# Hybrid attention layer on eight cores: tokens first, norm row spread by matmuls, identity made on chip, window and compressed keys merged, new order

## The chip, the cores and the metric

One Trainium2 chip, all 8 cores, one program on each. The time is the device time of the slowest core in microseconds. Each core computes 128 of the 1,024 output rows and holds what it needs for them by itself; the cores exchange nothing.

## The reference

The input is `x` (1, 1024, 1024) in fp32, with the weights of one layer. Cut to what matters:

```python
xn = rmsnorm(x, norm_g)                      # x * rsqrt(mean(x*x) + 1e-6) * g
proj = einsum('bsd,dc->bsc', xn, w_in)       # 5912 columns: q, kv, gates, z, qkv of the dilated branch, merge gates
# NSA branch, 8 heads, 2 groups: softmax over compressed blocks, over selected blocks (here all 16), over a window of 512
o_nsa = (g_cmp * o_c + g_slc * o_s + g_win * o_w) * silu(z_n)
# dilated branch, 8 heads: three patterns (128,1) (512,4) (2048,16), merged by their log-sum-exp
o_dil = dilated(q, k, v) * silu(z_d)
merged = sigmoid(m0) * (o_nsa @ w_br_nsa) + sigmoid(m1) * (o_dil @ w_br_dil)
out = rmsnorm(x + merged @ w_out, final_g)
```

## The kernel before, in words

**Precision.** Every product of the projections is made of three fp32r matmuls: each operand is cut into a high part (a rounded copy, by ScalarE) and a low part (the rest, by VectorE), and `three` (L535 to L538) adds high x high, high x low and low x high. So each weight chunk of 512 KB needs a `Wh` (L789) and a `Wl` (L959) ahead of its first use.

**Tokens.** The host rotates the tokens so that the core's own tile is the last of eight; they are taken in the order 7, 3, 4, 5, 6, 0, 1, 2 (`TILE_ORDER`, L50), so "tile 1" below is the second in this order. For each: `SQ` (ScalarE, L861: square sum, then a root), `NM` (VectorE, L1071: a reciprocal, then `xn = x * r * norm_gb` at L1079), `XT` (eight 128x128 transposes by TensorE at L548, then `xh` by ScalarE at L882 and `xl` by VectorE at L1092). There are three buffers for `x` and two for `xn`; SP loads tile n from n = 3 on when `xn` of tile n - 3 is done. `norm_gb` is `norm_g` repeated on 128 partitions, loaded by one DMA on ScalarE's queue (L869). The identity comes by a DMA on POOL's queue (L499).

**Units.** `VN7` and so on are value projections of a tile, `Q0` the NSA queries (its second half carries the gate matmuls), `Kslc`, `Kwin`, `K0` to `K3` keys, `Ck`, `Cv` with `CH` and `CO` the compression of keys and values, `V0.*`, `V1.*` values of the dilated branch, `Z`, `MG` gates, `BR` and `WO` the output projections. `:0` and `:1` are their parts, `E` evicts the next unit.

**Heads.** There are 24 attention items: 0 to 7 slc (1,024 keys), 8 to 15 wc (640 window keys and 64 compressed ones), 16 to 23 dil. For item i: `S` scores by TensorE (L692, L693) and on VectorE the mask table added and the maximum (L1125), `X` the exponential (ScalarE, L908), `N` the scaling (L1144 or L914), `T` transposes (L705, L707) with high and low parts (L921, L1150), `PV` the weighing (L734). A wc head has six score matmuls: window keys in 512 and 128 columns, compressed keys in 64, each against `qa` and `qb`. Its weighing has five matmuls with `v_win` and one with `v_cmp`, which has only 64 partitions. The mask table has one buffer, loaded by POOL for each kind: `tab_slc` (L505, with `wg`, `w2`, `pos` and seven small loads around it, L502 to L511), `tab_wc` (L523) when the maxima of item 7 are done, `tab_dil` (L527).

**Order.** All engines follow one list of words, `ORDER` (L123 to L153), written out by hand as a text: each engine walks it and issues its own part of each word. What stands ahead on an engine's list is issued first, whatever waits behind it. SP issues tokens and weight chunks in one line (L484 to L491); a chunk waits until the low cut of the chunk that had its place before is done. Behind the last unit that needs the tokens (`V1.3`) chunks also go into the tokens' own place (`over_h`, `over_l`).

Of the kernel before, what the change touches and what calls it, by code (L numbers as in the profile page):

```python
# [18 lines left out]
P = 128  # L19
# [77 lines left out]
def unit_names():  # L97
# [26 lines left out]
SQ0 NM0 SQ1 NM1 Wh Wl XT0 SQ2 NM2 XT1 VN7:0 Wh SQ3 Wl SQ4 NM3 NM4 XT2 VN3:0 VN3:1 SQ5 VN7:1 E Wh E NM5 XT3 Wh XT4 VN4:0 VN4:1  # L124
    GW VN5:0 E SQ6 VN5:1 Wl Wl NM6 E XT5 Q0:0 Wh SQ7 Wl NM7 XT6 VN6:0 VN6:1 E Wh Wl XT7 Q0:1 Wh Wl E Kslc.0:0 Kslc.0:1 Kslc.1:0
    E QT0 Kslc.1:1 QE0 VT:0 E VT:1 Wh Wh Wl
S0 E VTT Ck.0:0 Wl X0 N0 VTE Ck.0:1 T0
S1 Ck.1:0 Wh L0 X1 Ck.1:1 N1 T1 E Wl
S2 PV0 Kwin.0:0 X2 L1 Kwin.0:1 N2 PV1 E Wh Wh E
S3 T2 CHk:0 CHk:1 Kwin.1:0 Wl X3 L2 Kwin.1:1 N3 E Wl E  # L130
S4 T3 PV2 Cv.0:0 Cv.0:1 L3 X4 N4 O1 PV3 E T4
# [125 lines left out]
def read_schedule():  # L257
# [24 lines left out]
def program(nc, x, norm_g, final_g, w_chunks, w_gate, w1_in, w2_in, pos_in, ident_in, tab_slc_in, tab_dil_in, tab_wc_in,  # L282
# [6 lines left out]
    with top:  # L289
# [28 lines left out]
        def kv_set(n):  # L318
# [22 lines left out]
        kwa, kwb, kca, kcb, (v_win, v_cmp, pos) = wc_set[0:2], wc_set[2:4], wc_set[4:6], wc_set[6:8], wc_set[8:]  # L341
# [24 lines left out]
        s_const, s_ident, s_gpos, s_tab, s_aug, s_w1, s_w2 = (sem(n) for n in ("s_const", "s_ident", "s_gpos", "s_tab", "s_aug", "s_w1", "s_w2"))  # L366
        s_aug1, s_slope, s_tail = sem("s_aug1"), sem("s_slope"), sem("s_tail")
# [106 lines left out]
        with block:  # L474
            @block.sync
            def _(sp):
# [7 lines left out]
                for n, t in enumerate(TILE_ORDER):  # L484
                    if n >= 3:
                        sp.wait_ge(s_xn, n - 2)
                    sp.dma_start(xt[n % 3][:, :], x_v[t]).then_inc(s_x[n % 3], 16)
                    if n in (1, 3, 4, 5):
                        load_chunk((1, 3, 4, 5).index(n))
                for c in range(RING, len(CHUNKS)):  # L490
# [7 lines left out]
            def _(pool):  # L498
                pool.dma_start(ident[:, :], ident_in).then_inc(s_ident, 16)  # L499
# [34 lines left out]
            def _(pe):  # L534
# [5 lines left out]
                def turn_tile(n):  # L540

                    if n == 0:
                        pe.wait_ge(s_ident, 16)
# [731 lines left out]
```

## Time and profile before

| | us |
|---|---|
| median of 3 runs (328.4 to 328.96) | 328.79 |
| the profiled execution | 327.97 |
| its span, from the first to the last instruction | 326.4 |
| spans of the eight cores | 323.4 to 326.4 |
| TensorE busy (matmul) | 304.3, 93% |
| VectorE busy | 233.0, 71% |
| ScalarE busy | 207.3, 64% |
| GpSimd busy | 10.7, 3% |

| group of instructions (core 7) | count | mean, us |
|---|---|---|
| L959 VectorE low cut of a chunk, 128x1024 | 48 | 1.218 |
| L789 ScalarE high cut of a chunk, 128x1024 | 48 | 1.054 |
| L1092 VectorE `xl`, 128x1024 | 8 | 1.216 |
| L882 ScalarE `xh`, 128x1024 | 8 | 1.024 |
| L1079 VectorE `xn`, 128x1024 | 8 | 1.284 |
| L864 ScalarE square sum, 128x1024, and its read | 8 | 1.022 + 0.187 |
| L867 ScalarE root, 128x1 | 8 | 0.294 |
| L734 TensorE with `v_win`, 128 partitions, 256 columns | 40 | 0.292 |
| L734 TensorE with `v_cmp`, 64 partitions, 256 columns | 8 | 0.379 |
| L707 TensorE transpose of 64 columns | 8 | 0.273 |
| L705 TensorE transpose of 128 columns | 168 | 0.275 |

The chain of waits that ended last is TensorE for 77% of the span, VectorE 8%, DMA 7%, ScalarE 5%. A matmul's own duration counts its way through the array; matmuls overlap, so the cost of one is the time from its start to the next start. Start times are microseconds from the first instruction.

### The profile page before, as it was taken

The page shows a single profiled execution, that of the slowest core. Times are in us where ns is not written, and L with a number is a line of the kernel's source. Part 1 is how long each engine was busy: PE and PEld are TensorE (multiplying, and loading weights), DVE is VectorE, ACT ScalarE, POOL GpSimd, SP SyncE. Part 2 cuts the span into 40 slices and gives each one's busy share as a digit, 9 for nine tenths or more (in the row PEclk, how much of TensorE's full clock was granted, in tenths as well). Part 3 has the DMA queues.
Part 4 walks back from the last instruction along what each step waited for, and adds up shares of the span by engine and source line. Part 5 has one row for each costly group of instructions (what it writes and reads, how often), then busy time and mean ns, then how long its engine had stood idle before and what let it go on. Part 6 is the DMA issues. An engine that isn't in the chain of part 4 may idle for free.

```text
span 326.4 us, 4827 instructions; the slowest of 8 cores (323.4 to 326.4 us)
## 1 busy us (share of the span) xinstructions
PE 304.3 (93%) x1809; PEld 267.3 (82%) x1809; DVE 233.0 (71%) x437; ACT 207.3 (64%) x351; POOL 10.7 (3%) x24
## 2 busy tenths in 40 slices
PE   0498999999999999999999999999999999899992
PEld 0397988889988888888899899878989889688771
DVE  0687951658888876989667866658846347898994
ACT  2779565743745565956844655778757267897753
POOL 1060000000000010000000100000000100000000
PEclk9999999999999999999999999999999999998897
DMA  6898561121030221224422243501352603979901
GB/s 166 265 276 276 173 222 72 34 97 64 3 128 0 83 112 47 82 94 111 166 64 66 72 133 120 195 0 57 139 175 84 162 33 81 351 216 285 330 26 64
DMA packets 16406, 41.83 MB, mean 128 GB/s; under 512 B 1632, under 2 KB 7808, under 8 KB 16256
## 3 DMA queue, kind: packets, MB, share of 16 engines
q1 hardware_dynamic: 14976, 37.23, 35.4%
q0 software_dynamic: 1264, 3.78, 4.2%
q10 hardware_dynamic: 144, 0.52, 0.6%
q8 instruction: 14, 0.23, 0.3%
q14 instruction: 8, 0.07, 0.1%
HBM read 41.00 MB, written 0.52 MB: 127 GB/s over the span
## 4 chain that ended last, share of the span: by engine, by line
PE 77%; DVE 8%; DMA 7%; ACT 5%; issue 2%; SPq 0%; ACTq 0%; DVEq 0%
PE ps L536 19%; PE ps L538 18%; PE ps L537 18%; PE ps L734 6%; PE ps L705 6%; DMA xt<-in_x 5%; PE ps L693 3%; PE ps L692 3%; DMA raw<-in_w_chunks 2%; DVE wl L959 2%; ACT ka L820 1%; PE ps L649 1%; ACT prob L914 1%; DVE kb L979 1%; PE ps L548 1%
## 5 line engine op out<-in xcount | busy, mean ns | idle before, releaser
L536 PE MATMUL ps<-wh,xh 128*128 128x256 f32 (+1 forms) x224 | 72.0, 321 | 1.2 <-issue 0.7
L537 PE MATMUL ps<-wl,xh 128*128 128x256 f32 (+1 forms) x224 | 69.9, 312 | 0.0
L538 PE MATMUL ps<-wh,xl 128*128 128x256 f32 (+1 forms) x224 | 69.8, 312 | 0.0
L959 DVE TENSOR_TENSOR wl<-raw,wh 128x1024 fp32r<-128x1024 f32 x48 | 57.9, 1218 | 5.7 <-ACT wh L789 5.3
L789 ACT ACTIVATE wh<-raw 128x1024 fp32r<-128x1024 f32 x48 | 49.6, 1054 | 17.5 <-PE ps L538 14.9
L536 PE MATMUL ps<-xh,wh 128*128 128x512 f32 (+2 forms) x136 | 52.2, 384 | 0.0
L538 PE MATMUL ps<-xh,wl 128*128 128x512 f32 (+2 forms) x136 | 51.4, 378 | 0.0
L537 PE MATMUL ps<-xl,wh 128*128 128x512 f32 (+2 forms) x136 | 51.3, 377 | 0.0
L536 PEld LDWEIGHTS ps<-wh,xh 128*128 128x128 f32 x224 | 43.2, 193 | 4.6 <-issue 0.9
L538 PEld LDWEIGHTS ps<-wh,xl 128*128 128x128 f32 x224 | 43.2, 193 | 2.3
L537 PEld LDWEIGHTS ps<-wl,xh 128*128 128x128 f32 x224 | 43.3, 193 | 1.9
L1125 DVE CUSTOM_DVE_ANT_0 prob<-ps,table 128x1024 f32<-128x1024 f32 (+2 forms) x32 | 27.3, 871 | 14.7 <-PE ps L693 7.7
L921 ACT ACTIVATE pt<-ps 128x1024 fp32r<-128x1024 f32 (+1 forms) x24 | 22.9, 954 | 18.9 <-PE ps L734 9.1
L908 ACT ACTIVATE prob<-prob,negm 128x1024 f32<-128x1024 f32 (+2 forms) x32 | 27.6, 863 | 8.1 <-DVE negm L1129 8.1
L1150 DVE TENSOR_TENSOR pt<-ps,pt 128x1024 fp32r<-128x1024 f32 (+1 forms) x24 | 27.1, 1131 | 4.8 <-ACT pt L921 4.7
L538 PEld LDWEIGHTS ps<-xh,wl 128*128 128x128 f32 x136 | 25.5, 188 | 4.5
L536 PEld LDWEIGHTS ps<-xh,wh 128*128 128x128 f32 x136 | 25.6, 188 | 4.1
L537 PEld LDWEIGHTS ps<-xl,wh 128*128 128x128 f32 x136 | 25.6, 188 | 4.0
L820 ACT ACTIVATE ka<-ps 64x512 fp32r<-64x512 f32 x40 | 23.7, 592 | 7.6 <-PE ps L538 6.8
L705 PE MATMUL ps<-ident,prob 128*128 128x128 f32 x168 | 22.7, 275 | 0.9 <-ACT prob L914 0.9
L979 DVE TENSOR_TENSOR kb<-ps,ka 64x512 fp32r<-64x512 f32 x20 | 13.7, 687 | 12.1 <-ACT ka L820 12.0
L548 PE MATMUL ps<-ident,xn 128*128 128x128 f32 x64 | 10.2, 311 | 12.7 <-DVE xn L1079 12.3
(202 smaller groups left out, 469.4 us busy)
## 6 DMA issues: line engine op xcount, KB each, us to landing
raw<-in_w_chunks SPq DMA_DIRECT2D x50, 512.0 KB, 4.1
xt<-in_x SPq DMA_DIRECT2D x8, 512.0 KB, 7.7
over_h<-in_w_chunks SPq DMA_DIRECT2D x6, 512.0 KB, 6.8
over_l<-in_w_chunks SPq DMA_DIRECT2D x6, 512.0 KB, 6.9
w<-in_w POOLq DMA_DIRECT2D x1, 1024.0 KB, 6.1
norm_gb<-in_norm_g ACTq DMA_DIRECT2D x1, 512.0 KB, 7.4
table<-in_tab_slc POOLq DMA_DIRECT2D x1, 512.0 KB, 9.3
table<-in_tab_dil POOLq DMA_DIRECT2D x1, 512.0 KB, 7.8
```

The costliest lines, as they stand in the source:

```text
L536: nc.tensor.matmul(dst, lh, rh, start=first, stop=False, skip_group_check=True)
L537: nc.tensor.matmul(dst, lh, rl, start=False, stop=False, skip_group_check=True)
L538: return nc.tensor.matmul(dst, ll, rh, start=False, stop=last, skip_group_check=True)
L705: last = nc.tensor.transpose(turned[:, c:c + P], prob[:, c:c + P], ident[:, :])
L734: last = nc.tensor.matmul(dst, v, pt[0:rows, y, :, :].rearrange("p s q -> p (s q)"), start=(y == 0 and i % 2 == 0), stop=(y == len(tiles) ...
L789: nc.scalar.activation(high, given, ACT.Copy).then_inc(s_wh, 1)
L820: nc.scalar.activation(a[i][copy * DH:(copy + 1) * DH, c0:c0 + n], key_source(u, b, i), ACT.Copy).then_inc(s_eh, 1)
L908: nc.scalar.activation(prob[:, c0:c1], prob[:, c0:c1], ACT.Exp, bias=negm[:, y:y + 1], accum_out=lsum[:, y:y + 1]).then_inc(s_exp, 1)
L921: nc.scalar.activation(pt[:, 0:n, 0, :], turned[:, 0:n * P].rearrange("p (t q) -> p t q", q=P), ACT.Copy).then_inc(s_th, 1)
L959: nc.vector.tensor_tensor(low, given, high.bitcast(f32), ALU.subtract).then_inc(s_wl, 1)
L1125: nc.vector.tensor_tensor_reduce(prob[:, c0:c1], scores[:, c0:c1], table[:, c0:c1], 1.0, 3.0 * NEG, ALU.add, ALU.max, accum_out=smax[:, y: ...
L1150: nc.vector.tensor_tensor(pt[:, 0:n, 1, :], turned[:, 0:n * P].rearrange("p (t q) -> p t q", q=P), pt[:, 0:n, 0, :].bitcast(f32), ALU.subt ...
```

## The change

Seven things. (1) SP's loads follow a list, `LOADS`: a weight chunk directly behind the first token tile and another behind the second. (2) `norm_g` is loaded as one row (4 KB) into partition 0 of `table`, which GpSimd and VectorE have set to zero; two fp32 matmuls with a matrix of ones (`GB`) spread it over 128 partitions into PSUM; `xn` of the first tile is made in two halves straight from there, and ScalarE copies it into `norm_gb` for the others (`GC`). Seven matmuls `F` on the ones fill TensorE's wait. (3) The first tile's transposes, `xh` and `xl` go in two halves, and `VN7:0` waits for the first `xl` half only. (4) The identity is made by GpSimd (`memset`, `affine_select`). (5) POOL issues `tab_slc` and the small loads behind it once seven `xn` are done. (6) The compressed keys lie behind the window keys in `kwa` and `kwb`: the four short score matmuls of a wc head become two of 192 columns. `v_cmp` has 128 partitions, the upper 64 set to zero, and `prob` is padded to 128 columns for the last transpose; POOL sets that padding to zero after the transposes of all slc heads, ahead of its issue of `tab_wc`. (7) The order is new.

```diff
+F NM0 F GB F Wl SQ0 Wh GC XT0 F F NM1 SQ1 Wl F F VN7:0 Wh XT1 VN7:1 SQ2 NM2 NM3 SQ3 VN3:0 E XT2 E VN3:1 SQ4 NM4 XT3 Wh E SQ5
+    VN4:0 Wl NM5 Wl Wh GW VN4:1 XT4 E VN5:0 SQ6 VN5:1 SQ7 NM6 Q0:0 NM7 XT5 Wl Wh Wl Wh VN6:0 XT6 E VN6:1 XT7 Wh Q0:1 Wl Wh E Kslc.0:0
+    E QE0 Kslc.0:1 Kslc.1:0 E Wl QT0 Kslc.1:1 Wl VT:0 VT:1
...
+S7 T6 COk:0 E COk:1 CHv:0 L6 X7 CHv:1 N7 O3 K1.0:0 K1.0:1 E O5 Wl PV6 E Wh T7
+S8 K1.1:0 Wh L7 X8 N8 K1.1:1 Wl E PV7
+S9 T8 L8 Wl K0.0:0 X9 E N9 COv:0 O7
...
+LOADS = "x0 w0 x1 w1 x2 x3 x4 w2 w3 x5 x6 x7 w4".split()
...
-            [(f"kwa{g}", [P, WCOLS], r32) for g in range(NG)] + [(f"kwb{g}", [P, WCOLS], r32) for g in range(NG)]
-            + [(f"kca{g}", [P, CP], r32) for g in range(NG)] + [(f"kcb{g}", [P, CP], r32) for g in range(NG)]
-            + [("v_win", [P, NT - WT0, NG, 2 * DH], r32), ("v_cmp", [CP, NG, 2 * DH], r32), ("pos", [P, 2, CMP_STRIDE // 2, 2])],
+            [(f"kwa{g}", [P, WCOLS + CP], r32) for g in range(NG)] + [(f"kwb{g}", [P, WCOLS + CP], r32) for g in range(NG)]
+            + [("v_win", [P, NT - WT0, NG, 2 * DH], r32), ("v_cmp", [P, NG, 2 * DH], r32), ("pos", [P, 2, CMP_STRIDE // 2, 2])],
...
-                pool.dma_start(ident[:, :], ident_in).then_inc(s_ident, 16)
+                nc.gpsimd.memset(table[:, 0:HALF], 0.0).then_inc(s_zero, 1)
+                pool.wait_ge(s_zero, 1)
+                nc.gpsimd.memset(ident[:, :], 1.0).then_inc(s_ident, 1)
+                pool.wait_ge(s_ident, 1)
+                nc.gpsimd.affine_select(ident[:, :], ident[:, :], pattern=[[1, P]], base=0, channel_multiplier=-1,
+                                        compare_op=ALU.is_equal, fill=0.0).then_inc(s_ident, 1)
...
+                nc.gpsimd.memset(v_cmp[CP:P, :, :].bitcast(f32), 0.0).then_inc(s_pad, 1)
...
+                pool.wait_ge(s_xn, NT - 1)
                 pool.dma_start(table[:, :], tab_slc_in).then_inc(s_tab, 16)
...
+                pool.wait_ge(s_pad, 1)
+                pool.wait_ge(s_t, NH)
+                nc.gpsimd.memset(prob[:, WCOLS + CP:WCOLS + P], 0.0).then_inc(s_pad, 1)
 
                 pool.wait_ge(s_max, STAT0[NH])
                 pool.dma_start(table[:, 0:WCOLS + CP], tab_wc_in).then_inc(s_tab, 16)
...
-                        parts = [(kwa[g], kwb[g], 0, 0, HALF), (kwa[g], kwb[g], HALF, HALF, WCOLS), (kca[g], kcb[g], 0, WCOLS, WCOLS + CP)]
+                        parts = [(kwa[g], kwb[g], 0, 0, HALF), (kwa[g], kwb[g], HALF, HALF, WCOLS + CP)]
...
-                        last = nc.tensor.transpose(turned[0:CP, n:n + P], prob[:, n:n + CP], ident[:, :])
+                        last = nc.tensor.transpose(turned[:, n:n + P], prob[:, n:n + P], ident[:, :])
...
-                        tiles = [(v_win[:, t, h // HPG, :], P) for t in range(NT - WT0)] + [(v_cmp[:, h // HPG, :], CP)]
+                        tiles = [(v_win[:, t, h // HPG, :], P) for t in range(NT - WT0)] + [(v_cmp[:, h // HPG, :], P)]
...
+                pe.wait_ge(s_ones, 1)
                 for step in SCHEDULE:
-                    if step[0] == "U":
+                    if step[0] == "F":
+                        nc.tensor.matmul(ps[:, 1, 0:P], mix_nsa[:, 0, 0:P], mix_nsa[:, 0, 0:P], start=True, stop=True)
+                    elif step[0] == "GB":
+
+                        pe.wait_ge(s_g, 16)
+                        for b in range(2):
+                            nc.tensor.matmul(ps[:, 4 + b, :], mix_nsa[:, 0, 0:P], table[:, b * HALF:(b + 1) * HALF],
+                                             start=True, stop=True).then_inc(s_spread, 1)
...
-                act.dma_start(norm_gb[:, :], norm_g.partition_broadcast(P)).then_inc(s_const, 16)
+                act.wait_ge(s_zero, 1)
+                act.wait_ge(s_zero_dve, 1)
+                act.dma_start(table[0:1, :], norm_g.rearrange("(o d) -> o d", o=1)).then_inc(s_g, 16)
...
+                    elif step[0] == "GC":
+
+                        act.wait_ge(s_xn, 1)
+                        nc.scalar.activation(norm_gb[:, :], ps[:, 4:6, :].rearrange("p b c -> p (b c)"), ACT.Copy).then_inc(s_const, 1)
...
                     if n == 0:
-                        dve.wait_ge(s_const, 16)
+
+                        for b, done in ((0, s_xn_half), (1, s_xn)):
+                            cols = slice(b * HALF, (b + 1) * HALF)
+                            dve.wait_ge(s_spread, b + 1)
+                            nc.vector.scalar_tensor_tensor(xn[0][:, cols], xt[0][:, cols], stat[:, 2, 0:1], ps[:, 4 + b, :],
+                                                           ALU.mult, ALU.mult).then_inc(done, 1)
+                        return
```

## Rows read from the trace of the kernel before

**Rows 1.** Busy time by stretch: us, busy per engine (instructions), granted clock, DMA share, GB/s
```profile
0.00:40.00 40.00, 26.12 (x179) 24.18 (x180) 25.61 (x37) 25.99 (x47) 6.51 (x16) 1.00 0.77 231
10.00:20.00 10.00, 7.36 (x37) 6.59 (x37) 7.18 (x8) 6.66 (x11) 1.80 (x4) 1.00 0.88 282
30.00:40.00 10.00, 9.28 (x69) 8.63 (x68) 9.93 (x15) 7.29 (x15) 0.00 (x0) 1.00 0.51 174
40.00:280.00 240.00, 239.28 (x1457) 211.90 (x1455) 168.48 (x343) 149.53 (x259) 4.20 (x8) 1.00 0.30 96
280.00:320.00 40.00, 38.41 (x175) 31.18 (x176) 36.88 (x55) 30.07 (x42) 0.00 (x0) 0.93 0.71 226
```

**Rows 2.** The chain that ended last: start, us, what
```profile
1.19 10.02 DMA xt<-in_x
...
85.67 1.79 PE ps L649 x16
...
126.31 0.95 PE ps L734 x8
```

**Rows 3.** Instructions in order of time, the first 21 us: start, us, engine, line
```profile
0.25 0.10 POOL L1269 MEMSET const-float32-0.0<- 128x1 f32 x1 [0.25 <-issue]
...
7.99 1.03 ACT L864 ACTIVATE ps<-xt 128x1024 f32<-128x1024 f32 x1 [5.31 <-DMA xt<-in_x]
...
9.69 1.28 DVE L1079 SCALAR_TENSOR_TENSOR xn<-xt,stat,norm_gb 128x1024 f32<-128x1024 f32 x1
...
16.55 0.58 PE L536 MATMUL ps<-wh,xh 128*128 128x256 f32 x1 [0.30 <-DVE xl L1092]
...
17.15 0.42 PE L538 MATMUL ps<-wh,xl 128*128 128x256 f32 x1
...
17.36 0.41 PE L536 MATMUL ps<-wh,xh 128*128 128x256 f32 x1
...
20.41 0.28 PE L536 MATMUL ps<-wh,xh 128*128 128x256 f32 x1
...
20.54 0.28 PE L537 MATMUL ps<-wl,xh 128*128 128x256 f32 x1
```

**Rows 4.** The same view: VectorE's last token step and the first key projection
```profile
42.79 1.22 DVE L959 TENSOR_TENSOR wl<-raw,wh 128x1024 fp32r<-128x1024 f32 x1 [0.46 <-ACT wh L789]
43.93 1.22 DVE L1092 TENSOR_TENSOR xl<-ps,xh 128x1024 fp32r<-128x1024 f32 x1
...
46.59 0.47 PE L536 MATMUL ps<-xh,wh 128*128 128x512 f32 x1
```

**Rows 5.** The same view, SP's queue from 272 us to the end
```profile
273.02 0.65 SPq L482 DMA_DIRECT2D over_h<-in_w_chunks  x1
...
306.79 0.33 SPq L482 DMA_DIRECT2D raw<-in_w_chunks  x1
```

**Rows 6.** Loads: queue, count, KB each, median us to landing; and that of `kb`
```profile
table<-in_tab_slc POOLq DMA_DIRECT2D x1, 512.0 KB, 9.3
...
table<-in_tab_wc POOLq DMA_DIRECT2D x1, 352.0 KB, 3.2
...
ident<-in_ident POOLq DMA_DIRECT2D x1, 64.0 KB, 9.1
...
DMA to landing us min/median/max: 1.8/4.2/6.5
```

**Rows 7.** Instructions in order of time: TensorE at a wc head
```profile
181.29 0.75 PE L734 MATMUL ps<-pt,v_win 128*128 128x256 f32 x5
...
182.28 0.50 PE L692 MATMUL ps<-kwa,qa 128*128 128x512 f32 x1
...
182.85 0.22 PE L692 MATMUL ps<-kwa,qa 128*128 128x128 f32 x1
...
183.22 0.77 PE L705 MATMUL ps<-ident,prob 128*128 128x128 f32 x5
```

**Rows 8.** The same view: VectorE's mask and maximum of item 8
```profile
129.54 0.82 DVE L1125 CUSTOM_DVE_ANT_0 prob<-ps,table 128x640 f32<-128x640 f32 x1
```

More of the change, by code:

```diff
@@ L123 @@
 ORDER = """
[L124 to L131, printed above, removed]
@@ new lines @@
+S0 E N0 VTT Wh Ck.0:0 X0 Ck.1:0 VTE
+S1 L0 T0 Ck.0:1 Wh N1 X1 Wl Ck.1:1 Wh E E PV0
+S2 T1 L1 Kwin.0:0 N2 X2 E Kwin.0:1
+S3 Wl X3 PV1 T2 Wh L2 CHk:0 CHk:1 N3 Kwin.1:0 Kwin.1:1 E PV2
+S4 E T3 L3 Wl Cv.0:0 X4 Cv.0:1 N4 PV3 O1 T4
+S5 E Cv.1:0 L4 Wh Cv.1:1 N5 Wl X5 Wh Wl E
+S6 Wl Wh T5 X6 L5 N6 PV4 MG0:0 MG0:1 Wh PV5 E
+S7 T6 COk:0 E COk:1 CHv:0 L6 X7 CHv:1 N7 O3 K1.0:0 K1.0:1 E O5 Wl PV6 E Wh T7
+S8 K1.1:0 Wh L7 X8 N8 K1.1:1 Wl E PV7
+S9 T8 L8 Wl K0.0:0 X9 E N9 COv:0 O7
+S10 E Wh COv:1 K0.0:1 T9 X10 Wl PV8 Wh L9 K0.1:0 N10 Wh Wh Wl
@@ new lines @@
+S11 Q1:0 Wl X11 T10 PV9 N11 Wh Q1:1 L10 Wl K0.1:1 E O9
+S12 E T11 L11 V0.0:0 PV10 V0.0:1 X12 N12 Wl
+S13 Wl Wh PV11 T12 N13 X13 E V0.1:0 L12 V0.1:1 O11 T13
+S14 L13 PV12 N14 E X14 Z0:0 PV13 Wh Wl
+S15 T14 L14 Wl V0.2:0 Wh X15 N15 Wl Z0:1 L15 PV14 Wh E T15 V0.2:1 Wl QT1 V0.3:0 Wh V0.3:1 QE1 O13 E
+S16 Z1:0 Wh Wh PV15 Wl Wh Wl E Wl Z1:1 X16 N16
+S17 E T16 K2.0:0 L16 K2.0:1 X17 O15 Wh ZT0 N17 G0 PV16 ZT1 G1
+S18 E T17 X18 L17 Wh Wh N18 Wl Wl K2.1:0 K2.1:1 PV17
+S19 E T18 V1.0:0 V1.0:1 X19 Wh Wl N19 L18 E Wl T19 Wh Wh
@@ L276 @@
 SCHEDULE = read_schedule()
+assert SCHEDULE.index([step for step in SCHEDULE if step[0] == "U" and BANK[step[1]] == 1][0]) > max(
+    i for i, step in enumerate(SCHEDULE) if step[0] == "F")
 TURNS = [step for step in SCHEDULE if step[0] in ("QT", "T", "ZT")]
@@ L482, in load_chunk @@
                     sp.dma_start(loaded(c), w_chunks[c].rearrange("p (i c) -> p i c", c=QUARTER)).then_inc(s_raw[RAW[c]], 16)
-                for n, t in enumerate(TILE_ORDER):
+                for word in LOADS:
+                    n = int(word[1:])
+                    if word[0] == "w":
+                        load_chunk(n)
+                        continue
                     if n >= 3:
                         sp.wait_ge(s_xn, n - 2)
[L487 to L490, printed above, removed]
+                    sp.dma_start(xt[n % 3][:, :], x_v[TILE_ORDER[n]]).then_inc(s_x[n % 3], 16)
+                for c in range(sum(word[0] == "w" for word in LOADS), len(CHUNKS)):
                     load_chunk(c)
@@ L542, in turn_tile @@
                     if n == 0:
[L543 to L544 removed]
+                        pe.wait_ge(s_ident, 2)
+                        pe.wait_ge(s_xn_half, 1)
+                    else:
+                        pe.wait_ge(s_xn, n + 1)
+                    if n == 1:
+                        pe.wait_ge(s_const, 1)
                     if n >= 2:
@@ L547, in turn_tile @@
                     for k in range(KT):
+                        if n == 0 and k == KT // 2:
+                            last.then_inc(s_turn_half, 1)
+                            pe.wait_ge(s_xn, 1)
                         last = nc.tensor.transpose(ps[:, 2 + 2 * (n % 2) + k // 4, (k % 4) * P:(k % 4 + 1) * P],
@@ L603, in dense @@
                         t = u[1]
-                        if part == 0:
+                        if t == OWN and part == 0:
+                            pe.wait_ge(s_xl_half, 1)
+                        else:
                             pe.wait_ge(s_xl, TILE_ORDER.index(t) + 1)
@@ L1080, in normed @@
                                                    ALU.mult, ALU.mult).then_inc(s_xn, 1)
+                nc.vector.memset(mix_nsa[:, 0, 0:P], 1.0).then_inc(s_ones, 1)
+                nc.vector.memset(table[:, HALF:T], 0.0).then_inc(s_zero_dve, 1)
                 nc.vector.memset(eps[:, :], EPS).then_inc(s_warm, 1)
@@ L1090, in _ @@
                         t, bank = TILE_ORDER[n], 2 + 2 * (n % 2)
+                        if n == 0:
+                            for k, high, low in ((0, s_xh_half, s_xl_half), (4, s_xh, s_xl)):
+                                dve.wait_ge(high, 1)
+                                nc.vector.tensor_tensor(xl[:, k:k + 4, t * P:(t + 1) * P], ps[:, 2 + k // 4, :].rearrange("p (k t) -> p k t", t=P),
+                                                        xh[:, k:k + 4, t * P:(t + 1) * P].bitcast(f32), ALU.subtract).then_inc(low, 1)
+                            continue
                         dve.wait_ge(s_xh, n + 1)
```

69 lines of the change are left out of this document (34 added, 35 removed).

## The prediction

> **What bounds the kernel now.** I read the busy time by stretch first [rows 1]. From 40 to 280 us TensorE is busy for 239.28 of 240 us, VectorE for 168.48 and the DMA engines for a third. So in the middle a microsecond of TensorE work is a microsecond of time, and a new order has next to no idle time (0.72 us) to win there. TensorE's idle time lies ahead of 40 us (40 - 26.12 = 13.9 us) and behind 280.
>
> The start [rows 2, 3]: the chain of waits begins with a token transfer. The first tile is in SBUF at 7.99 us, when its sum of squares starts; `xn` of it runs from 9.69 to 10.97 us, and the first projection (VN7) begins only at 16.55. There the next 128x256 matmul starts after 0.21 us (17.15, 17.36), later after 0.13 (20.41, 20.54): 256 columns in 0.21 us are TensorE's 1.2 GHz level, in 0.13 the 2.4 GHz one, though the granted clock stands at 1.00 in both [rows 1]. The faster pace comes after some 8 us of transposes and matmuls with short gaps. Later VectorE sets the pace: busy 9.93 of 10 us from 30 to 40 [rows 1], and its last `xl` ends at 45.15, 1.4 us before the first key projection at 46.59 [rows 4], which needs all eight tiles. From there on next to nothing stops TensorE.
>
> The tail [rows 5]: V1.3's end releases the loads into the tokens' place, the first issued at 273.02 us, the last load of all at 306.79; from 280 to 320 DMA is busy 0.71 of the time and VectorE 36.88 of 40 us [rows 1], and the kernel ends 53.4 us after V1.3.
>
> **The change, part by part.** The profiled execution took 327.97 us, 1.6 more than its span of 326.4; the median of the runs is 328.79, 0.8 above it. I sum differences and apply them to the median.
>
> *Loads at the start.* Queued ahead of the first sum are now two tiles of 512 KB (tokens and the broadcast norm row), and both are there at 8 us. After the change the first tile leads alone; the norm row is 4 KB. I estimate that issue and the way out take the first 2.5 us, so 1 MB took 5.5 us, and half takes some 2.8: tile 0 at **5.3 us** (bounds 4.5, at the 282 GB/s of [rows 1], and 6.5), then one block of 512 KB each 1.8 us (DMA at 282 GB/s [rows 1]). The norm row of 4 KB waits for two memsets (nearest row: 0.10 us for one column on GpSimd [rows 3]; 512 columns at the pace of an `xn` would be 0.64, and I take 0.5, bounds 0.1 and 1.0). It is issued near 1.5 us. Loads of 8 KB took 1.8 us at least, 4.2 in the median; the identity, 64 KB among the big loads, took 9.1 [rows 6]. I take landing at **5.0 us** (3.5 after issue, as only one tile and a weight chunk are under way; ends 3.3 and 10.6). The spread is two fp32 matmuls of 512 columns. An fp32 matmul of 130 columns shows as two records, 16 of which take 1.79 us at the fast pace [rows 2]: 0.22 us per 130 columns, 0.86 per 512, and 1.7 at the slow level, which I take since the three fillers ahead and behind don't keep TensorE busy. Spread halves end at 6.75 and 8.45 us. The square sum (1.03 + 0.19 + 0.29) ends at 6.8, so `xn` half one is 7.0 to 7.7, half two 8.5 to 9.2 (half of 1.28 plus 0.05 each). Transposes: after the filler, 8.9 to 10.6 (8 x 0.213). ScalarE copies the norm row out between (9.25 to 10.3) and the two halves of `xh` (to 11.45); VectorE's `xl` half is there at 11.6, and with fillers VN7 starts at **12.5** against 16.55.
>
> Not all of that lasts. ScalarE now takes SQ1 after XT0, so `xn` of tile 1 is ready only at 14.4. Stepping on in the new order with 1.47 us for a square sum with its root, 1.0 for `xh`, 1.05 for a weight cut, and on VectorE 1.4 for an `xn`, 1.14 for `xl` and for a low cut [rows 4], 0.4 for two value evictions: tile 1's `xl` ends at 17.45, `xn` of tiles 2, 3, 4, 5 at 19.2, 20.6, 24.9, 28.9; Q0's first half starts at 30 (it waits for the low cuts behind the fifth and sixth `xn`), XT7 at 37.5, Q0's second half at 38.4 and takes 4.6 (12 matmuls of 512 columns at 0.235 and the gate matmuls), so the last `xl` ends near 41 and the key projection starts at 43.0. With each item rounded up by its read or start delay it starts at 43.8. Against 46.59 that is 2.8 to 3.6; I take **-3.2 us**, bounds -1 (VectorE's list is as long as before, and one late item passes on) and -5. The tokens aren't the limit in this: their transfers lose 0.5 MB of norm row, 64 KB of identity and, by the wait for the seventh `xn`, the 512 KB mask table that lay among them [rows 6]. That table is now issued near 33 us; with 9.3 us it lands at 43, when the key projection only starts that goes ahead of the first head. The seven small POOL loads behind it (0.5 us to issue one) end by 50, which is early enough too. Identity by GpSimd: three passes of at most 1 us, ready by 4, first read at 8.9: nothing. The wait XT1 now has for the norm copy (10.3) is over before `xn` of tile 1. Fillers lie in idle time: nothing.
>
> *Keys merged.* A window head's scores are six matmuls; behind the two of 512 columns the four short ones run from 182.85 to 183.22, 0.37 us [rows 7]. Two of 192 columns replace them: by columns 2 x 0.09 (0.235 x 192/512), and no more than two of 256 columns, 0.24. I take 0.20, so 0.17 per head, 8 heads: **-1.4 us** (bounds -1.0 and -1.5).
>
> *v_cmp on 128 partitions.* The six weighing matmuls of a head run from 181.29 to 182.28, 0.99 us; eight of the same columns in an slc head take 0.95 [rows 2, 7], so six should take 0.71. What sets the six apart is the one matmul on 64 partitions. With all 128: 0.28 per head, **-2.2 us** (bounds -0.8, if only the 0.10 us goes by which its record is longer, and -2.5). The transpose with 64 columns (L707) takes the 0.27 us of a full one: nothing. The Trainium skill (TensorEngine Tiling (Array Packing), Key Properties) says that a change of tiling mode drains the array; with 64 rows it agrees with the trace, and for the 64-column transpose, where its duration shows no drain, it would add as much again, 2.2 us. The measurement goes first.
>
> *The padding and the table wait.* The memset of 64 columns of `prob` is on GpSimd, beside the heads: nothing. But POOL now waits for the transposes of all eight slc heads before it issues the window table, which before landed 3.2 us after its issue and was there when the score pass began at 129.54 [rows 6, 8]. In the new order T7 ends at about 128.3 on the old scale, so the table lands at 131.7 and VectorE waits some 2.2 us in S8, with L7, X8's sums and N8 behind it. TensorE meanwhile has S8 and both halves of K1.1, 0.8 + 5.6 us, to about 134.8; L7 then ends at 134.4 and T8's input near 136, and S9 and PV7 lie ahead of T8. It just fits: nothing, bounds 0 and +2.3.
>
> *New order.* The weight cuts and evictions ahead of each head differ by at most two, and the same chunks follow V1.3. The tail is tied to V1.3's end by the loads: shift with it, 0, bounds -1.5 (the idle 1.59 of 40 us) and +1.5.
>
> Sum: -3.2 - 1.4 - 2.2 = -6.8 us, so **322.0 us** (the profiled execution would be 321.2).
>
> **Rivals.** *The start gives its gain back.* VectorE and ScalarE have the same list before XT7; for it speaks VectorE's 9.93 of 10 us, against it that loads and Q0 come earlier. It leaves -3.6: 325.2. *The heads wait.* The table wait, or VectorE at 168.48 of 240 us with TensorE 3.6 us quicker, takes 2.3 us back: 324.3. *Slower: the norm row lands late.* It is a single partition, issued behind tile 0, and xn0 hangs on it, with SQ1, XT1 and the rest of ScalarE's list behind XT0. Each microsecond beyond 5.0 costs one. At 10.6 (the identity's 9.1 us after issue) the start is 5.6 later: 327.6. If it is served only behind all that is queued with it, five blocks of 512 KB that end near 5.3 + 4 x 1.8 = 12.5 us and a landing of 1.8 more, 14.3 (9.3 late), 331.3; it decides beyond 11.8. For it speaks the identity's row, against it that the 8 KB loads took at most 6.5 us. The Trainium skill (DMA: Bandwidth & Descriptors, Rules for kernel authors) says that a leading dimension under 16 confines a DMA to as many engines at most; by it a one-row load waits in one engine's share of the big loads, and no row here shows a one-row load on this queue. *Nothing changes:* the merged matmuls cost what the four did, the v_cmp drain stays, and the start is given back: 328.8.
>
> **How the numbers follow.** Forecast with both gains (319.5 to 324) 0.58; start given back 0.20; heads wait 0.11; late norm row past break-even 0.06; no change 0.03; more gain than 9.3 us, 0.02. Faster is the sum of the first three and the last, 0.91; the measurement can tell 0.2%, 0.66 us, from no change. The range runs from 319.5 (start -4.5, matmuls -3.8, tail -1.0) to 326.0 (start -1, matmuls -1.8): what lies out is the late row, no change, and the rare far ends.
>
> **What would show it.** VN7's first matmul near 12.5 us and the key projection near 43.5; the norm row's two matmuls ending by 9 us; short window scores of 0.20 us and six weighing matmuls in 0.71; S8's VectorE pass waiting about 2 us with TensorE still busy; V1.3 ending near 266 and 53.4 us behind it. Wrong it would be if the two norm matmuls start after 10 us, if TensorE shows idle time between 40 and 200, or if the tail grows.

## The result, and the profile after

The kernel after takes **325.27 us** (median of 4 runs, 324.94 to 326.06) against 328.88 for the kernel before beside it (328.4 to 329.11): ratio 0.9896, 95% interval 0.9874 to 0.9917. It is faster by 3.6 us where 6.8 were forecast. Beside the second set of experiments, on another chip, it took 324.11 against 328.88, ratio 0.9863 (0.9839 to 0.9886). The experiments below say which terms of the sum held and which did not.

The first view to read is the spans by core of the profiled execution, which took 326.06 us.

```profile
core 0: 320.9 us, clock 0.997
core 1: 321.1 us, clock 0.997
core 2: 323.2 us, clock 0.986
...
core 7: 324.3 us, clock 0.980
```

Core 7 is the slowest, and the views below are of it. The first is TensorE's instructions in order of time from 0 to 17 us (start, duration, engine, line, operation), to be read beside [rows 3].

```profile
1.12 1.22 PE L779 MATMUL ps<-mix_nsa 128*128 128x128 f32 x4 [1.12 <-DVE mix_nsa L1149]
8.01 3.78 PE L784 MATMUL ps<-table,mix_nsa 128*128 128x512 f32 x4 [5.66 <-DMA table<-in_norm_g]
11.58 0.63 PE L779 MATMUL ps<-mix_nsa 128*128 128x128 f32 x2
12.01 1.92 PE L581 MATMUL ps<-ident,xn 128*128 128x128 f32 x8
...
14.90 0.39 PE L561 MATMUL ps<-wh,xh 128*128 128x256 f32 x1
```

TensorE waits 5.66 us for the norm row, and the two spreading matmuls start at 8.01, when by the forecast they are nearly over (8.45). ScalarE's part of the same view tells when the row was issued and when tile 0 and the first weight chunk were there.

```profile
1.70 0.47 ACTq L918 DMA_DIRECT2D table<-in_norm_g  x1
...
5.26 1.03 ACT L911 ACTIVATE ps<-xt 128x1024 f32<-128x1024 f32 x1 [1.56 <-DMA xt<-in_x]
...
8.30 1.06 ACT L836 ACTIVATE wh<-raw 128x1024 fp32r<-128x1024 f32 x1 [1.56 <-DMA raw<-in_w_chunks]
12.61 1.02 ACT L930 ACTIVATE norm_gb<-ps 128x1024 f32<-128x1024 f32 x1 [3.25 <-DVE xn L1139]
```

The chain of waits shows the row's transfer itself (start, us, what):

```profile
1.70 6.26 DMA table<-in_norm_g
```

The row of 4 KB, issued at 1.70, landed 6.26 us later, at 7.96: behind all of tile 0 (landed 5.24), and shortly before the last of the first weight chunk (8.28). On the other cores it landed at 5.93 to 7.75; on all eight that is 0.8 to 2.7 us after tile 0, and from 1.9 us before the weight chunk to 0.6 after it. The trace has the row as one data packet of 4 KB. On core 7 that packet began at 7.44 and took 0.16 us, and 316 packets of 4 KB from the big loads had begun before it (tile 0 and the weight chunk are 256 together). So on this core nearly all of the 6.26 us went by before the packet began. VectorE's part of the view carries the delay on.

```profile
6.77 0.17 DVE L1132 RECIPROCAL stat<-stat 128x1 f32<-128x1 f32 x1 [5.15 <-ACT stat L914]
10.21 0.75 DVE L1139 SCALAR_TENSOR_TENSOR xn<-xt,stat,ps 128x512 f32<-128x512 f32 x1 [3.28 <-PE ps L784]
11.82 0.75 DVE L1139 SCALAR_TENSOR_TENSOR xn<-xt,stat,ps 128x512 f32<-128x512 f32 x1 [0.87 <-PE ps L784]
```

The token's own statistic is ready at 6.94; `xn` waits 3.28 us for the spread row. The halves of `xn` start at 10.21 and 11.82, not at 7.0 and 8.5.

The end of the token stage on VectorE, to be read beside [rows 4]:

```profile
43.35 1.21 DVE L1167 TENSOR_TENSOR xl<-ps,xh 128x1024 fp32r<-128x1024 f32 x1
```

The last `xl` ends at 44.56, and the key projection starts at 46.31 on this core, 0.3 us before the 46.59 of the kernel before. The next fence is the middle: TensorE around the first wc head, in order of time.

```profile
128.88 0.25 PE L727 MATMUL ps<-kwa,qa 128*128 128x192 f32 x1
128.97 0.28 PE L728 MATMUL ps<-kwb,qb 66*128 66x192 f32 x1
129.08 0.41 PE L561 MATMUL ps<-xh,wh 128*128 128x512 f32 x1
...
134.36 0.39 PE L563 MATMUL ps<-xh,wl 128*128 128x512 f32 x1
135.74 1.21 PE L771 MATMUL ps<-pt,v 128*128 128x256 f32 x8 [0.99 <-DVE pt L1225]
...
168.44 0.28 PE L771 MATMUL ps<-pt,v_cmp 128*128 128x256 f32 x1
168.56 0.71 PE L740 MATMUL ps<-ident,prob 128*128 128x128 f32 x5
```

The short scores now run from 128.88 to 129.08, 0.20 us as forecast, where [rows 7] have 0.37; `v_cmp`'s matmul holds the pace (168.44 to 168.56, 0.12 us). But TensorE, which should not have waited in S8, stands still for 0.99 us ahead of PV7. VectorE there, against [rows 8], and then POOL:

```profile
133.38 0.83 DVE L1200 CUSTOM_DVE_ANT_0 prob<-ps,table 128x640 f32<-128x640 f32 x1 [1.29 <-DMA table<-in_tab_wc]
...
134.47 1.22 DVE L1225 TENSOR_TENSOR pt<-ps,pt 128x1024 fp32r<-128x1024 f32 x1
```

```profile
128.70 0.15 POOL L545 MEMSET prob<- 128x64 f32 x1 [6.15 <-PE ps L740]
129.20 0.56 POOL L548 DMA_DIRECT2D table<-in_tab_wc  x1 [0.35 <-issue]
```

POOL waits for the last slc head's transposes, clears the padding and issues the table at 129.20; VectorE gets it at 133.38. L7, the input of PV7, runs only behind it.

The last view is the busy time by stretch of core 7 (columns as in [rows 1]).

```profile
0.00:40.00 40.00, 31.45 (x199) 27.45 (x200) 26.07 (x41) 26.79 (x50) 5.92 (x17) 0.98 0.67 209
40.00:280.00 240.00, 238.28 (x1451) 211.88 (x1450) 169.47 (x347) 151.72 (x263) 5.76 (x12) 0.99 0.31 100
...
34.00:39.00 5.00, 5.00 (x33) 4.63 (x32) 4.93 (x9) 4.17 (x9) 1.59 (x4) 0.82 0.71 211
116.00:120.00 4.00, 4.00 (x26) 3.34 (x25) 1.34 (x3) 1.42 (x4) 0.00 (x0) 0.81 0.15 59
243.00:249.00 6.00, 6.00 (x44) 5.82 (x43) 1.04 (x3) 2.43 (x6) 1.06 (x2) 0.84 0.43 125
```

The last three rows are stretches ahead of the tail with a granted clock of 0.81 to 0.84; the kernel before had 1.00 in them. V1.3 ends at 270.89 (first load into the tokens' place) and the span 53.4 us later, the same 53.4 as before.

### The profile page after: what moved, and what is told of

Same layout as the page of the kernel before. It is cut to its first block, busy times and chain, and to the rows that moved or that the text cites. A ratio compares the mean times of both kernels' runs of the same rounds, so it can differ in the third digit from the quotient of the medians.

```text
span 324.3 us, 4851 instructions; the slowest of 8 cores (320.9 to 324.3 us)
## 1 busy us (share of the span) xinstructions
PE 306.4 (94%) x1811; PEld 268.4 (83%) x1811; DVE 232.9 (72%) x441; ACT 208.3 (64%) x353; POOL 11.7 (4%) x28
## 3 DMA queue, kind: packets, MB, share of 16 engines
q0 software_dynamic: 1232, 3.72, 3.7%
## 4 chain that ended last, share of the span: by engine, by line
PE 83%; DVE 8%; DMA 3%; ACT 3%; issue 1%; POOL 0%; ACTq 0%; DVEq 0%; POOLq 0%
PE ps L561 20%; PE ps L563 20%; PE ps L562 20%; PE ps L771 6%; PE ps L740 6%; PE ps L728 3%; PE ps L727 3%; PE ps L581 2%; DMA table<-in_norm_g 2%; DVE wl L1018 2%; DMA table<-in_tab_wc 1%; PE ps L684 1%; PE ps L784 1%; DVE xl L1018 1%; DVE prob L1200 1%; DVE pt L1225 1%
## 5 line engine op out<-in xcount | busy, mean ns | idle before, releaser
L740 PEld LDWEIGHTS ps<-ident,prob 128*128 128x128 f32 x168 | 19.2, 141 | 3.9 <-issue 1.9
```

Of the source, the lines that this page charges most:

```text
L740: last = nc.tensor.transpose(turned[:, c:c + P], prob[:, c:c + P], ident[:, :])
```

## The experiments

All eight kernels below ran in two sets of four, each set on one chip with the kernel before beside it. To compare them I read four marks in every trace and average them over the eight cores, since one core's start differs from the next by up to 3 us: the first matmul of VN7, the first of the key projection, the time from there to V1.3's end, and the rest.

| kernel | VN7 | key projection | to V1.3's end | rest |
|---|---|---|---|---|
| before | 16.12 | 45.76 | 226.51 | 53.0 |
| after, first measurement | 13.93 | 45.10 | 223.44 | 53.5 |
| after, beside the second set | 13.89 | 44.85 | 222.94 | 53.0 |
| mask table first | 13.85 | 44.88 | 222.61 | 53.1 |
| norm row first | 10.89 | 41.78 | 222.98 | 52.8 |
| row and table first | 11.14 | 42.13 | 222.58 | 52.9 |
| no norm row | 11.13 | 42.24 | 222.94 | 52.8 |
| before, both head changes | 15.88 | 45.61 | 222.79 | 53.1 |
| before, `v_cmp` on 128 | 15.96 | 45.38 | 223.71 | 53.2 |
| before, keys merged | 16.17 | 45.49 | 225.46 | 53.1 |

The table already sorts the question: what the change lacks against the forecast stands in its second column. The theory was that the norm row's late landing took it; the rivals were that the start gives its gain back in any case, and that the heads brought less than forecast.

**The mask table ahead of the padding.** POOL issues the window table when the maxima are done, and clears the padding afterwards.

```
+                pool.wait_ge(s_max, STAT0[NH])
+                pool.dma_start(table[:, 0:WCOLS + CP], tab_wc_in).then_inc(s_tab, 16)
                 pool.wait_ge(s_pad, 1)
                 pool.wait_ge(s_t, NH)
                 nc.gpsimd.memset(prob[:, WCOLS + CP:WCOLS + P], 0.0).then_inc(s_pad, 1)
-                pool.wait_ge(s_max, STAT0[NH])
-                pool.dma_start(table[:, 0:WCOLS + CP], tab_wc_in).then_inc(s_tab, 16)
```

> The changed kernel with the window table's load issued ahead of GpSimd's wait for the slc transposes and the memset of the padding. Table theory: the TensorE gap of 1.4 us at 134 us (ahead of PV7) is gone and the time falls by 0.9 us from 325.3 to 324.4. Clock theory (the missing gain went to stretches at a granted clock of 0.81): no change, 325.3, and the cores' mean clock stays near 0.98.

Measured: 323.70 us (322.60 to 325.62), ratio 0.986 (0.9825 to 0.9896). TensorE's idle time ahead of PV7 is gone on all eight cores. From the key projection to V1.3's end they took 222.56 to 222.67 us; with the late table (the kernel after in the second set, at full clock) they took 222.67 to 223.44. So the wait costs from nothing to 0.8 us by core, 0.33 in the mean (222.94 - 222.61), a third of the 0.9 that was expected. In the time of the slowest core it does not show: the ratio is that of the kernel after in the second set.

**The norm row first.** ScalarE's first instruction is now the row's load; the spread multiplies that one row, so nothing has to be zero and the two waits go.

```
-                nc.gpsimd.memset(table[:, 0:HALF], 0.0).then_inc(s_zero, 1)
-                pool.wait_ge(s_zero, 1)
...
-  matmul(ps[:, 4 + b, :], mix_nsa[:, 0, 0:P], table[:, b * HALF:(b + 1) * HALF], ...)
+  matmul(ps[:, 4 + b, :], mix_nsa[0:1, 0, 0:P], table[0:1, b * HALF:(b + 1) * HALF], ...)
...
-                act.wait_ge(s_zero, 1)
-                act.wait_ge(s_zero_dve, 1)
                 act.dma_start(table[0:1, :], norm_g...)
...
-                nc.vector.memset(table[:, HALF:T], 0.0).then_inc(s_zero_dve, 1)
```

> The changed kernel with the norm row's load issued first of all on ScalarE's queue: the spread reads one partition only (K = 1), so the zeros and the waits for them go. Row theory: the row lands before 5 us (7.96 in the changed kernel's core 7), VN7 starts 2 to 3 us earlier (12.3 against 14.9), the key projection near 44 against 46.3, the time falls by 2.3 to 323.0. Start-given-back theory (VectorE and ScalarE lists set the pace behind the first tile): VN7 is earlier, but the key projection moves by under 0.5 us and the time stays at 325.0.

Measured: **320.53 us** (320.03 to 321.19), ratio 0.976 (0.9733 to 0.9787), 7.9 us less than before. The 323.0 expected was reckoned from 325.3, the time of the first measurement; against the ratio of 0.9863 in the second set the edit is worth some 3.4 us, not 2.3. TensorE of core 0, its slowest, in order of time:

```profile
3.73 3.78 PE L782 MATMUL ps<-table,mix_nsa 1*128 1x512 f32 x4 [1.38 <-DMA table<-in_norm_g]
...
8.34 1.94 PE L579 MATMUL ps<-ident,xn 128*128 128x128 f32 x8
...
11.64 0.56 PE L559 MATMUL ps<-wh,xh 128*128 128x256 f32 x1
```

ScalarE and VectorE of the same core:

```profile
0.80 0.51 ACTq L914 DMA_DIRECT2D table<-in_norm_g  x1
...
5.74 1.03 ACT L909 ACTIVATE ps<-xt 128x1024 f32<-128x1024 f32 x1 [2.90 <-DMA xt<-in_x]
...
8.02 1.06 ACT L834 ACTIVATE wh<-raw 128x1024 fp32r<-128x1024 f32 x1 [0.81 <-DMA raw<-in_w_chunks]
...
7.25 0.16 DVE L1128 RECIPROCAL stat<-stat 128x1 f32<-128x1 f32 x1 [6.17 <-ACT stat L912]
7.45 1.41 DVE L1135 SCALAR_TENSOR_TENSOR xn<-xt,stat,ps 128x512 f32<-128x512 f32 x2
```

Issued at 0.80 instead of 1.70, the row landed at 2.2 to 3.8 us on all cores instead of 5.9 to 8.0, and `xn` starts 0.04 us behind its reciprocal: `xn` now waits for the token tile and no longer for the row. VN7 waits for something else again. ScalarE gets to the first weight chunk when that lands (8.02), and then to the norm copy and `xh`; in the chain of waits of the first 14 us the first transfer is this chunk on seven cores and the token tile on one. Multiplying one row instead of 128 is no part of the gain: both shapes take 3.78 us. VN7 starts 3.0 us earlier in the mean, and the key projection 3.1 (41.78 against 44.85): a microsecond at VN7 is one at the key projection.

**Both.** The two edits above together.

> Both edits together, row first and table first. Row and table theories: -2.3 - 0.9 = 322.1 us. If the clock takes back what the waits give, the mean granted clock falls below 0.98 and the time stays above 323.5.

Measured: 320.50 us (319.83 to 320.88), ratio 0.9755 (0.9727 to 0.9782). The wait ahead of PV7 is gone and the time is that of the norm row alone within the interval; the 0.4 us that the middle gained (222.58 against 222.98) went to a start that was 0.35 later in this profiled execution.

**No norm row at all.** The row's load is left out, the spread multiplies constants that the two memsets write (so the norm weights of the first rms norm are left out).

```
-                act.dma_start(table[0:1, :], norm_g...).then_inc(s_g, 16)
-                        pe.wait_ge(s_g, 16)
+                        pe.wait_ge(s_zero, 1)
+                        pe.wait_ge(s_zero_dve, 1)
-                nc.gpsimd.memset(table[:, 0:HALF], 0.0)
+                nc.gpsimd.memset(table[:, 0:HALF], 1.0 / P)
-                nc.vector.memset(table[:, HALF:T], 0.0)
+                nc.vector.memset(table[:, HALF:T], 1.0 / P)
```

> The changed kernel with no load of the norm row at all: the spread is made of constants that give ones, so norm_g is left out of the computation. It bounds what any earlier row can give. Row theory: xn of tile 0 waits only for its own square sum (6.9 us), VN7 near 11.5 us, key projection near 43.5, time 322.5. Start-given-back theory: as e2, 325.0.

Measured: 321.13 us, ratio 0.9772 (0.9731 to 0.9812). This kernel keeps the memsets, the waits for them and the 128 rows, and has no row to wait for; it starts VN7 at 11.13 like the two before it. So zeros and waits show no cost of their own, and a row that is loaded first shows none either: what cost the start was the row's landing. ScalarE of core 6, its slowest, shows what is late next.

```profile
8.10 1.06 ACT L837 ACTIVATE wh<-raw 128x1024 fp32r<-128x1024 f32 x1 [2.13 <-DMA raw<-in_w_chunks]
9.06 1.01 ACT L930 ACTIVATE norm_gb<-ps 128x1024 f32<-128x1024 f32 x1
9.96 0.59 ACT L936 ACTIVATE xh<-ps 128x512 fp32r<-128x512 f32 x1
```

ScalarE waits 2.13 us for the first weight chunk, which stands ahead of the first `xh` in its order, and then copies the norm row for 1.01; VN7 hangs on the `xh` and `xl` behind them. In this run and in the one with the row first, VN7 starts 3.2 to 3.9 us behind the start of that high cut on all sixteen cores, on eleven of them by at most 3.3. This is a second limit, at some 11 us.

**The kernel after, again,** as it stands, beside the three below.

> The changed kernel as it is, run beside the three part experiments on one chip. It stood at 0.9896 of the time before on another chip, so about 325.0 here if that chip is no special case. Theory A (the whole of what the forecast lacked is the late norm row and the wait for the mask table): 325.0, since the kernel with both mended stood at 320.5. Rival (the first chip, whose profiled run granted a lower clock over several short windows, cost the change a part of its gain): 322 to 323.5 here.

Measured: 324.11 us (323.14 to 324.94), ratio 0.9863 (0.9839 to 0.9886). The mean granted clock was 0.994 to 0.999 on all cores; here is the same view as the last three rows above, for core 7:

```profile
34.00:39.00 5.00, 5.00 (x44) 4.91 (x43) 4.93 (x8) 4.59 (x7) 2.95 (x6) 1.00 0.67 211
116.00:120.00 4.00, 4.00 (x27) 3.29 (x26) 3.01 (x8) 3.29 (x8) 0.94 (x2) 1.00 0.00 2
243.00:249.00 6.00, 6.00 (x53) 6.00 (x53) 1.65 (x5) 0.00 (x0) 1.05 (x2) 1.00 0.51 179
```

No core has a lower clock ahead of 315 us here. The way from the key projection to V1.3's end was 224.58 on core 7 in the first measurement and is 222.68 here; over the cores the mean fell by 0.5 us. The rival named for this run, 322 to 323.5, is out: the clock alone did not keep the change from 322. But it does go with the 1.2 us between the two measurements. In the first, 30 of the 32 spans (four executions, eight cores) had a mean clock of 0.978 to 0.989, and the spans are 321.9 us in the mean. In the second all 48 had 0.994 or more, and the mean is 320.7. In the mask-table run six spans at 0.976 to 0.979 took 322.3 in the mean, the other 42 took 320.2.

**The head changes alone.** The kernel before with both: `kca` and `kcb` become the last 64 columns of `kwa` and `kwb`, `v_cmp` has 128 partitions and the last transpose 128 columns. POOL sets both paddings to zero, that of `prob` behind its issue of the window table.

```
-[(f"kwa{g}", [P, WCOLS], r32)] ... [(f"kca{g}", [P, CP], r32)]
+[(f"kwa{g}", [P, WCOLS + CP], r32)]
-("v_cmp", [CP, NG, 2 * DH], r32)
+("v_cmp", [P, NG, 2 * DH], r32)
-last = nc.tensor.transpose(turned[0:CP, n:n + P], prob[:, n:n + CP], ident[:, :])
+last = nc.tensor.transpose(turned[:, n:n + P], prob[:, n:n + P], ident[:, :])
```

> The kernel before with the two changes to the window and compressed heads and nothing else: keys merged, and the last tile of weights turned over on 128 partitions. The forecast gives 1.4 and 2.2 us, 3.6 in all: ratio 0.989. Theory A (heads as forecast): V1.3's end 3.4 to 3.8 us earlier after the key projection than the 226.5 us of before. Rival (the heads bring only about 2, the weights that are turned over arrive no sooner): ratio 0.994. Rival (a denser stream loses it to the clock): ratio 0.997 or more with granted-clock windows near 0.8 ahead of 290 us.

Measured: 324.53 us (324.13 to 325.10), ratio 0.9873 (0.9853 to 0.9893). The middle takes 222.79 us instead of 226.51, 3.7 less, on a forecast of 3.6; on all cores it lies between 222.72 and 222.88. TensorE of core 0 at a wc head:

```profile
125.73 0.25 PE L696 MATMUL ps<-kwa,qa 128*128 128x192 f32 x1
125.82 0.27 PE L697 MATMUL ps<-kwb,qb 66*128 66x192 f32 x1
125.93 1.04 PE L709 MATMUL ps<-ident,prob 128*128 128x128 f32 x8
```

The time is also that of the whole change beside it (324.11, the intervals overlap): the new start, with its late row, brings 0.4 us in the medians and nothing that the intervals can tell. The old order has one new wait in this run and in the one with merged keys alone, shown there.

**`v_cmp` on 128 partitions alone.** The kernel before with the second and third pair of lines above and the two paddings, and with the keys apart.

> The kernel before with the compressed values on 128 partitions and the last transpose padded, keys not merged. Forecast term 2.2 us of a span of 327: ratio 0.9933; bounds of the forecast 0.8 (0.9975) and 2.5 (0.992). If the two head changes add up, this and the kernel with merged keys alone make the sum of the kernel with both.

Measured: 325.60 us (324.61 to 326.34), ratio 0.9903 (0.9878 to 0.9929). The middle is 2.8 us shorter (226.51 - 223.71), 0.35 per head, where 0.28 were forecast with 2.5 us as the bound. In the kernel before, the six weighing matmuls of a wc head, from their first start to the next instruction, took 1.07 or 1.08 us in five of the eight heads and 0.99 in three; here they take 0.80 and 0.71. That is 0.28 in every head, on all cores, as forecast. The rest lies behind them, in the matmul that follows. The kernel before, core 7:

```profile
178.11 0.38 PE L734 MATMUL ps<-pt,v_cmp 64*128 64x256 f32 x1
178.42 0.50 PE L536 MATMUL ps<-wh,xh 128*128 128x512 f32 x1
178.75 0.39 PE L537 MATMUL ps<-wl,xh 128*128 128x512 f32 x1
```

The same head of this run, core 7:

```profile
174.51 0.28 PE L741 MATMUL ps<-pt,v_cmp 128*128 128x256 f32 x1
174.63 0.40 PE L541 MATMUL ps<-wh,xh 128*128 128x512 f32 x1
174.86 0.40 PE L542 MATMUL ps<-wl,xh 128*128 128x512 f32 x1
```

The matmul on 64 partitions takes 0.31 us to the next start instead of 0.12, and the one behind it 0.33 instead of 0.23. That 0.1 us a head was not in the forecast. The six transposes, whose last now has 128 columns instead of 64, take 0.57 or 0.63 us from the first start to the next instruction in both kernels, by what surrounds them; only directly behind `v_cmp`, in one head of eight, do they gain 0.06. So the 64-column transpose cost nothing that can be seen.

**Keys merged alone.**

> The kernel before with the window and compressed keys in one buffer of a group, so that a head takes two score products of 256 and 128+ columns fewer calls, nothing else. Forecast term 1.4 us: ratio 0.9957; bounds 1.0 and 1.5. A rival: the two score products wait longer for the softmax's buffer, and nothing is gained: ratio 1.000.

Measured: 327.58 us (lowest 326.60), ratio 0.9957 (0.9939 to 0.9976). The middle is 1.05 us shorter, where 1.4 was forecast with bounds 1.0 and 1.5. What is missing is one wait of TensorE, here on core 7:

```profile
139.86 0.44 PE L656 MATMUL ps<-w,hid 64*64 64x64 f32 x4 [0.50 <-DVE kb L978]
```

TensorE gets there earlier and waits for VectorE's eviction of `kb`, 0.49 to 0.51 us on all eight cores, in this run and in the one with both head changes. The kernel before and the kernel after, with its new order, have no wait at this place. Without it the merged keys would have brought some 1.5 us, an estimate from 1.05 + 0.50. Alone the two head changes make 3.85, together 3.72: they add up.

## Why the prediction was partly right, by its own steps

**The heads: right in the sum and in the mechanism.** Keys merged and `v_cmp` were put at 1.4 + 2.2 = 3.6; they measure 3.7 together. The split was off, 1.05 and 2.8, and 2.8 lies past the bound of 2.5; that the sum agrees is partly chance, as the 0.6 us too little for `v_cmp` stands against the wait of 0.5 us that the old order adds to the merged keys. The short scores take the 0.20 us of the forecast. The six weighing matmuls take 0.71 to 0.80 us in the kernel after, by what stands around them, on 0.71. I had costed the head that took 0.99 in the kernel before; others took 1.08, but the 0.28 between the two kernels is the same in all. The term left out the 0.1 us that the matmul behind `v_cmp` loses as well. The Trainium skill (TensorEngine Tiling (Array Packing), Key Properties) says that changing the tiling mode drains the engine. The trace agrees for the matmul on 64 partitions (0.19 us at it and 0.1 at the next); for the transpose of 64 columns, where it would have added up to 2.2 us, no loss shows.

**The start: the failed step is the landing of the norm row.** The forecast had "landing at 5.0 us (3.5 after issue, as only one tile and a weight chunk are under way)". It was issued near the time assumed (1.70 for 1.5) and landed at 7.96, 6.26 after issue. Everything ahead of it held on core 7: tile 0 landed at 5.24 (5.3), the memsets took 0.52 and 0.48 (0.5), the square sum's chain ended at 6.73 (6.8). With it the halves of `xn` were 3.2 to 3.3 us late and VN7 2.4 late on core 7. The term of -3.2 became -0.3 on core 7 and -0.7 in the mean of the cores. The price on record, "each microsecond beyond 5.0 costs one", holds over the landings measured. On all eight cores VN7 starts 6.8 to 6.9 us behind the first spreading matmul, from 5.97 and 12.86 on core 4 to 8.01 and 14.90 on core 7. That the row was 3.0 late and VN7 only 2.4 is because the steps between were put at 7.5 us. By the 6.9 a row landing at 5.0 would give VN7 at 11.9 and, 31 us later, the key projection at 42.9, some 2.8 ahead of the mean of before: an estimate, and near the term. With the row first, landing at 2.2 to 3.8, VN7 starts at 10.9 in the mean and the key projection at 41.8, 4.0 ahead of before.

I had weighed this very wait and called it a rival, but with its condition in the wrong place. I asked from which landing the change turns slower (beyond 11.8) and gave that 0.06; the landings between 5.0 and 11.8, each of which takes its share of 3.2 us, had no case of their own. Nor could the sign that I named (the norm matmuls starting after 10 us) show them: they started at 8.01. The 8 KB loads with 4.2 us in the median [rows 6] were a nearer row for the value, and a wait behind the two big loads queued ahead nearer still: by the estimate's own pace these two end near 5.3 + 1.8 = 7.1 us. The Trainium skill (DMA: Bandwidth & Descriptors, Rules for kernel authors) says that an outermost dimension of size c below 16 confines a DMA to c engines at most. It counts by the slowest dimension that is not of size 1, so that a single row waits in one engine's share of the big loads was my inference. The traces agree in part: the row went as one packet, which began behind 228 to 316 packets of the big loads, and issued 0.9 us earlier, ahead of both, it landed within 3 us of its issue. Which engine took it, and why it waited so long there, no run shows.

**The start gives its gain back: not by the mechanism named.** That rival gave 325.2, and the result is 325.27, but the number agrees by chance. It said that VectorE's list takes the gain back. The way from VN7 to the key projection took 30.9 to 31.0 us on four of the eight cores of the kernel after in the first measurement, on seven beside the second set, and about that with the row first (30.6 to 31.1), whether VN7 started at 10 us or at 15. The forecast had 30.5 to 31.3. So an earlier VN7 is not given back. The way itself is longer in the new order, which the forecast had priced in: in before it took 29.6 us in the mean. That is why of 2.2 us at VN7 only 0.7 reach the key projection.

**The table wait: half right.** The wait of VectorE was forecast (2.2 us; 1.29 on core 7), TensorE was to stay busy with K1.1, and the step "it just fits: nothing" failed: TensorE was idle for 0.99 us ahead of PV7 on core 7, and for 0 to 0.94 by core in the run at full clock. The table came at 133.38, 1.7 later than the 131.7 taken, by 4.0 us of landing for 3.2 and a later issue. PV7 does not wait for VectorE's later items, it waits for L7, directly behind the mask. The wait costs 0.3 us in the mean and can't be told in the time.

**New order, tail: right.** 53.0 us behind V1.3 before and, at full clock, after (53.5 in the first measurement, with its lower clocks); TensorE is busy 238.28 of the 240 us from 40 to 280, which leaves 1.7 us of idle time, the wait for the table included.

**In sum,** by the marks of the second set: heads -3.7, start -0.8 (44.85 against 45.61 for the same heads with the old start), the rest of the new middle +0.2 (222.94 against 222.79): -4.3 where -6.8 was forecast, beside a measured -4.8. In the first measurement it was -3.6; the other 1.2 goes with its lower clocks. What is missing is the norm row: cured, it gave -3.1 at the key projection (44.85 to 41.78), and in time the ratio went from 0.9863 to 0.976, some 3.4 us.

**Open.** In the first measurement the change brought 1.2 us less than in the second (3.6, 4.8). The spans and clocks above point to the clock: its cores 4 to 7 had stretches near 0.81 ahead of the tail and took 31.4 us from VN7 to the key projection where cores 0 to 3 took 30.9. The two were on different chips, no run tells what brought the stretches, and the intervals of the two ratios overlap, so this is argued from the rows and not tested. A row issued late on purpose, a start without the filler matmuls, and ScalarE's copy of the norm row moved behind the first `xh` were not tried. The version with the row and the table first is the best here, 0.9755 of before; whether the second edit adds anything to the first is not settled.

## What to carry to other kernels

A small load on the path of the first result is best issued ahead of every big one: 0.9 us of earlier issue was some 4 us of earlier landing here. When a change hangs the start on a new transfer, give its landing a range with a price at each point, not only the point at which the sign turns. Undo the parts one at a time on top of the old kernel as well as on the new one: here the heads alone gave the whole change's time, which says at once where to look. It also shows waits that a part meets only in the old order, as the 0.5 us of the merged keys.

## What the runs showed of the hardware

One row of 4 KB into one partition, two packets in the record, took 6.3 us behind 1 MB of big loads on another engine's queue (up to 6.9 on one core of the mask-table run), and 1.4 to 3.0 us ahead of them. An fp32 matmul of 512 columns took 1.8 us at the start (3.57 us from the first start of two to the next instruction), and with one row instead of 128 the record of the two is as long, 3.78. A matmul on 64 partitions between those on 128 cost some 0.35 us a head, 0.28 up to the next instruction and 0.1 behind it; a transpose of 64 columns cost no more than one of 128. In the kernel without the norm row the granted clock of core 6 fell to 0.55 in the mean from 12 to 19 us, behind 5 us in which TensorE was busy for 2.79; the busy time by stretch of that core:

```profile
7.00:12.00 5.00, 2.79 (x21) 2.45 (x22) 3.11 (x4) 3.90 (x6) 0.00 (x0) 1.00 1.02 307
12.00:19.00 7.00, 6.17 (x32) 5.76 (x31) 4.37 (x6) 4.31 (x8) 0.00 (x0) 0.55 0.66 234
```

The way of that core from VN7 to the key projection took 32.3 us; on the other cores it took 30.7 to 31.0.
